# Second attention: suffix sums from high and low parts, and the scores of two heads issued together

## What was changed

The masked softplus values of a head are split, as the weights are: ScalarE copies them to `sp_hi` (rounded to the single-pass type), VectorE writes what is left to `sp_lo`, and each sum becomes four single-pass matmuls with `from_r` and `ones_r` instead of two in float32. `sp_hi` lies on the bytes of `b_l`, and `sp_lo` on those of `b_sp`, so ScalarE's wait ahead of `b_l` becomes one for the sums. GpSimd makes the two constant matrices once. The scores of heads n and n+1 are made together in the even slots; the even head takes partitions 0 to 63 of the keys and queries, the odd one 64 to 127, and each has its own bank.

```diff
+        from_r = place("from_r", [P, P], F32R)
+        ones_r = place("ones_r", [P, P], F32R)
...
-        b_l = place("b_l", [P, 2, 3 * P])
-        b_sp = place("b_sp", [P, 2, 3 * P])
+        sp_hi = place("sp_hi", [P, 2, 3 * P], F32R)
+        b_l = place("b_l", [P, 2, 3 * P], offset=at[0] - 2 * 3 * P * 4)
+        sp_lo = place("sp_lo", [P, 2, 3 * P], F32R)
+        b_sp = place("b_sp", [P, 2, 3 * P], offset=at[0] - 2 * 3 * P * 4)
...
+            nc.gpsimd.tensor_tensor(ones_r[:, :], ones[:, :], ones[:, :], ALU.mult)
+            nc.gpsimd.tensor_tensor(from_r[:, :], from_on[:, :], ones[:, :], ALU.mult).then_inc(s_const, 1)
...
                 act.wait_ge(s_z, n + 1)
                 if n >= 2:
-                    act.wait_ge(s_sp, n - 1)
+                    act.wait_ge(s_cum, n - 1)
...
                     nc.scalar.activation(b_att[:, m % 2], b_z[:, m % 2], ACT.Exp).then_inc(s_att, 1)
+                if n < H:
+                    act.wait_ge(s_spm, n + 1)
+                    nc.scalar.activation(sp_hi[:, n % 2], b_sp[:, n % 2], ACT.Copy).then_inc(s_sphi, 1)
...
                     nc.vector.tensor_tensor(b_z[:, m % 2], b_z[:, m % 2], bank[4][:, 0:SEEN],
                                             ALU.subtract).then_inc(s_arg, 1)
+                if n < H:
+                    dve.wait_ge(s_sphi, n + 1)
+                    nc.vector.tensor_tensor(sp_lo[:, n % 2], b_sp[:, n % 2], sp_hi[:, n % 2].bitcast(F32),
+                                            ALU.subtract).then_inc(s_splo, 1)
...
             def head_slot(n):
 
-                if n < H:
+                if n < H and n % 2 == 0:
                     if n >= 2:
-                        pe.wait_ge(s_zread, n - 1)
-                    z = bank[2 + n % 2]
-                    matmul(z[:, 0:T], head_part(b_kT, n, slice(0, P)), head_part(b_qT, n, slice(0, T)), start=True,
-                           stop=True)
-                    matmul(z[:, T:SEEN], head_part(b_kT, n, slice(P, T)), head_part(b_qT, n, slice(P, T)), start=True,
-                           stop=True).then_inc(s_z, 1)
+                        pe.wait_ge(s_zread, n)
+                    pair = (n, n + 1)
+                    for m in pair:
+                        matmul(bank[2 + m % 2][:, 0:T], head_part(b_kT, m, slice(0, P)),
+                               head_part(b_qT, m, slice(0, T)), start=True, stop=True)
+                    for m in pair:
+                        matmul(bank[2 + m % 2][:, T:SEEN], head_part(b_kT, m, slice(P, T)),
+                               head_part(b_qT, m, slice(P, T)), start=True, stop=True).then_inc(s_z, 1)
                 if 0 <= n - 1 < H:
                     m = n - 1
-                    pe.wait_ge(s_spm, m + 1)
+                    pe.wait_ge(s_splo, m + 1)
                     if m >= 1:
                         pe.wait_ge(s_arg, m)
                     sums = bank[4]
-                    matmul(sums[:, 0:SEEN], from_on[:, :], b_sp[:, m % 2], start=True, stop=False)
-                    matmul(sums[:, P:T], ones[:, :], b_sp[:, m % 2, T:SEEN], start=False, stop=True).then_inc(s_cum, 1)
+                    for i, part in enumerate((sp_hi, sp_lo)):
+                        matmul(sums[:, 0:SEEN], from_r[:, :], part[:, m % 2], start=i == 0, stop=False)
+                        ins = matmul(sums[:, P:T], ones_r[:, :], part[:, m % 2, T:SEEN], start=False, stop=i == 1)
+                    ins.then_inc(s_cum, 1)
```

More of the change, by code:

```diff
@@ L260, in trunk @@
         s_cum = sem("cum_made")
+        s_sphi = sem("sp_hi_made")
+        s_splo = sem("sp_lo_made")
         s_arg = sem("arg_made")
@@ L469, in _ @@
             nc.gpsimd.memset(hide[:, :], 0.0).then_inc(s_const, 1)
-            pool.wait_ge(s_const, 3)
+            nc.gpsimd.tensor_tensor(ones_r[:, :], ones[:, :], ones[:, :], ALU.mult)
+            nc.gpsimd.tensor_tensor(from_r[:, :], from_on[:, :], ones[:, :], ALU.mult).then_inc(s_const, 1)
+            pool.wait_ge(s_const, 4)
             for c0, n in ((0, T), (T, P)):
@@ L475, in _ @@
                                             channel_multiplier=-1).then_inc(s_const, 1)
-            pool.wait_ge(s_const, 7)
+            pool.wait_ge(s_const, 8)
             for i in range(H):
@@ L1078, in _ @@
             rstd_diagonal()
-            dve.wait_ge(s_const, 7)
+            dve.wait_ge(s_const, 8)
             def head_slot(n):
```

## What the kernel has to compute

```python
def stick_breaking_mixer(hn, w_qkv, w_out):
    b, s, _ = hn.shape                                   # s = 256
    qkv = (hn @ w_qkv).reshape(b, s, 3, N_HEADS, HEAD_DIM)   # 16 heads of 64
    q, k, v = qkv[:, :, 0], qkv[:, :, 1], qkv[:, :, 2]
    scale = 1.0 / math.sqrt(HEAD_DIM)
    outs = []
    for blk in range(s // BLOCK):                        # BLOCK = 128
        start = blk * BLOCK
        end = start + BLOCK
        z = jnp.einsum('bqhd,bkhd->bhqk', q[:, start:end], k[:, :end],
                       preferred_element_type=jnp.float32) * scale
        t_idx = start + jnp.arange(BLOCK)[:, None]
        s_idx = jnp.arange(end)[None, :]
        strict = s_idx < t_idx
        log_beta = jax.nn.log_sigmoid(z)
        log_1mb = jnp.where(strict, jax.nn.log_sigmoid(-z), 0.0)
        after = lax.cumsum(log_1mb, axis=3, reverse=True) - log_1mb
        att = jnp.where(strict, jnp.exp(log_beta + after), 0.0)
        outs.append(jnp.einsum('bhqk,bkhd->bqhd', att, v[:, :end].astype(jnp.float32)))
    y = jnp.concatenate(outs, axis=1)
    return y.reshape(b, s, D_ATTN).astype(hn.dtype) @ w_out
```

## Where the time went without the edit

| | before |
|---|---|
| time, median of 3 | 1742.31 us (1742.23 to 1744.11) |
| profiled execution, its own time | 1742.46 us |
| its span in the trace | 1740.6 us |
| PE busy | 1706.8 us (98%) |
| DVE busy | 1283.9 us (74%) |
| ACT busy | 1062.8 us (61%) |
| POOL busy | 66.1 us (4%) |
| granted TensorE clock, mean | 0.997 |

### Its profile

How to read it: one execution, slowest core, us unless ns; L and a number is a source line. 1 busy time by engine, 2 the same in 40 slices (tenths; PEclk the granted TensorE clock), 3 DMA queues, 4 the chain that set the end, 5 groups by cost and what they waited for, 6 DMA issues and landing times.

```text
span 1740.6 us, 25170 instructions
## 1 busy us (share of the span) xinstructions
PE 1706.8 (98%) x9677; PEld 1469.9 (84%) x9677; DVE 1283.9 (74%) x1103; ACT 1062.8 (61%) x983; POOL 66.1 (4%) x94
## 2 busy tenths in 40 slices
PE   8999999999999999999999999999999999999997
PEld 8999998799998988688888888888888888888885
DVE  6554454465544654588898898989988988998988
ACT  5343443454443555467777777777777777777775
POOL 0100000001110021000000000000000000000000
PEclk9999999999999999999999999999999999999998
DMA  9433333255555533289999999999999999999992
GB/s 344 165 122 122 122 122 122 68 193 176 193 174 195 188 110 111 85 288 371 362 356 376 353 364 372 361 364 355 372 373 352 368 374 353 366 373 363 354 379 102
DMA packets 256302, 463.91 MB, mean 267 GB/s; under 512 B 7232, under 2 KB 56416, under 8 KB 256240
## 3 DMA queue, kind: packets, MB, share of 16 engines
q1 hardware_dynamic: 254624, 457.22, 73.5%
q0 software_dynamic: 1616, 5.80, 0.9%
HBM read 460.90 MB, written 2.10 MB: 266 GB/s over the span
## 4 chain that ended last, share of the span: by engine, by line
PE 93%; ACT 3%; DVE 2%; issue 1%; DMA 0%; SPq 0%; ACTq 0%; DVEq 0%
PE bank L1314 90%; PE bank L1751 1%; DVE w_lo L835 1%; ACT w_hi L530 1%; PE bank L1501 1%; ACT g_hi L752 1%; ACT x_hi L553 0%; PE bank L1435 0%; DMA h<-in_x 0%; DVE a_s L977 0%; DVE nmax L982 0%; ACT a_pT L613 0%; PE bank L1735 0%; ACT a_s L603 0%; ACT hn L537 0%
## 5 line engine op out<-in xcount | busy, mean ns | idle before, releaser
L835 DVE TENSOR_TENSOR w_lo<-raw,w_hi 128x2048 fp32r<-128x2048 f32 x435 | 994.7, 2291 | 281.0 <-ACT w_hi L530 277.4
L530 ACT ACTIVATE w_hi<-raw 128x2048 fp32r<-128x2048 f32 x435 | 833.7, 1920 | 388.8 <-PE bank L1314 387.6
L1314 PE MATMUL bank<-w_hi,g_hi 128*128 128x512 f32 x896 | 355.2, 396 | 1.5 <-DVE g_lo L1196 1.5
L1314 PE MATMUL bank<-w_lo,g_hi 128*128 128x512 f32 x896 | 349.6, 390 | 0.0
L1314 PE MATMUL bank<-w_hi,g_lo 128*128 128x512 f32 x896 | 348.8, 389 | 0.0
L1314 PE MATMUL bank<-x_hi,w_hi 128*128 128x256 f32 x960 | 274.2, 286 | 0.1
L1314 PE MATMUL bank<-x_hi,w_lo 128*128 128x256 f32 x960 | 271.6, 283 | 0.0
L1314 PE MATMUL bank<-x_lo,w_hi 128*128 128x256 f32 x960 | 271.6, 283 | 0.0
L1314 PEld LDWEIGHTS bank<-w_lo,g_hi 128*128 128x128 f32 x896 | 168.1, 188 | 36.1
L1314 PEld LDWEIGHTS bank<-w_hi,g_hi 128*128 128x128 f32 x896 | 168.4, 188 | 34.4 <-issue 1.6
L1314 PEld LDWEIGHTS bank<-w_hi,g_lo 128*128 128x128 f32 x896 | 168.5, 188 | 33.1
(11 more groups left out here) (202 smaller groups left out, 1622.7 us busy)
## 6 DMA issues: line engine op xcount, KB each, us to landing
raw<-in_moe_w_gate_up SPq DMA_DIRECT2D x224, 1024.0 KB, 6.5
raw<-in_moe_w_down SPq DMA_DIRECT2D x112, 1024.0 KB, 5.5
raw<-in_dil_w_in SPq DMA_DIRECT2D x36, 1024.0 KB, 4.9
raw<-in_ffn_w_gate_up SPq DMA_DIRECT2D x28, 1024.0 KB, 5.1
raw<-in_ffn_w_down SPq DMA_DIRECT2D x14, 1024.0 KB, 4.9
raw<-in_sb_w_qkv SPq DMA_DIRECT2D x12, 1024.0 KB, 4.9
raw<-in_dil_w_out SPq DMA_DIRECT2D x4, 1024.0 KB, 4.8
raw<-in_sb_w_out SPq DMA_DIRECT2D x4, 1024.0 KB, 4.8
```

The costliest lines, as they stand in the source:

```text
L530: nc.scalar.activation(w_hi[:, b], raw[:, a], ACT.Copy).then_inc(s_hi, c[s_hi].step())
L835: nc.vector.tensor_tensor(w_lo[:, b], raw[:, a], w_hi[:, b].bitcast(F32), ALU.subtract).then_inc(s_split, c[s_split].step())
L1314: return nc.tensor.matmul(*a, **k)
```

## Expected

The prediction took TensorE to be the limit where the change acts. Sums 8.9 us plus pairs 3.6 us, less 3.5 us of waits, gave 9 us less: 1733.3 us, range 1727 to 1741 us.

## Timing with the edit

New time over old: 0.9968, so close to no change.

| | before | after |
|---|---|---|
| time, median | 1742.41 us (1742.23 to 1744.11) | 1736.61 us (1736.40 to 1739.25) |
| ratio, with its 95% interval | | 0.9968 [0.9956, 0.9979] |
| span of the profiled execution | 1740.6 us | 1734.7 us |
| PE busy | 1706.8 us | 1695.2 us |
| DVE busy | 1283.9 us | 1291.3 us |

A forecast was written before the change was run, and what follows sets the result against it.

The forecast's parts named there:

- TensorE is the limit, and a gain there carries to the end: Expert stage: ScalarE waits 208.8 us for TensorE, TensorE hardly for a slab (3.3 us), so savings should reach the end.
- The sums save 8.9 us, 0.55 us each: In 16 sums: four single-pass matmuls take about 0.5 us instead of 1.06 us, 8.9 us less in all.
- The pairs save 3.6 us, a third of two heads' scores: In 8 score pairs: a third of 1.7 us less the gaps, 0.45 us each; may be zero or twice that.
- the reasoning by neighbouring passes: In paired scores: one head's pass can run beside the other's where they adjoin; no trace row showed it.
- A longer way to the sums costs 3 to 4 us, 0.6 us in eight slots: TensorE waits some 0.6 us in six odd slots and perhaps two last ones, queues at times later: 3 to 4 us.
- half a unit: Ahead of the odd slot: 24 x 0.12 = 2.9 us, with one shortened slot (about 1.7 us) making 4.6 us.
- The way is scores, logarithm, mask, copy, subtraction, each at once behind the one before: Scores to sums: masked values after 4.2 us, then ScalarE copy and VectorE subtraction, about 0.5 us each, make 5.2 us.
- a way to a bad outcome, in most slots: Slab splits of 1.9 and 2.3 us delay new operations, TensorE waits over 1 us in each of 16: 1750 us; slower 0.08.
- the forecast of 9 us: Whole kernel: 8.9 + 3.6 - 3.5 = 9 us less, 1733.3 us; faster 0.80.

## Review

### Why the time fell by 5.8 us, and less than forecast

The main cause of the gain is that the scores of two heads, which use different halves of TensorE's rows, ran side by side in the time of one: 0.85 us for a pair instead of 1.7 us, 6.7 us over eight pairs. With the pairs alone the kernel took 1735.22 us against 1742.43 us, the whole gain of the change (1736.61 us) and more. The single-pass sums freed 5.5 us of TensorE, but together with the pairs their input came so late that TensorE waited it all away: 6.05 us more in gaps. With the sums alone the ratio was 0.9995 [0.9986, 1.0004], and the attention was 1.9 us shorter, with 1.5 us lost to a low clock in it.

Step by step, against what had been forecast (a slot is the place in TensorE's list where it makes the scores of one head, the sums of the head before and the values of the one before that; now the even slots have the scores of two heads and the odd ones none):

- **TensorE is the limit, and a gain there carries to the end**: right. Its chain was unbroken for 90 us before, and of the 6.2 us that the attention lost, 5.9 us are missing in the span.
- **The sums save 8.9 us, 0.55 us each**: over-sized. They went from 1.06 to 0.72 us in most slots, 5.5 us in all. I had scaled the pace of matmuls of 256 columns, 0.12 us apart. In the sums a matmul of 384 columns with high parts was followed after 0.28 us and one of 128 columns with low parts after 0.15 us, where that pace gives 0.18 and 0.06 us. Behind projection matmuls and without a wait (at 695.73 us) the first took 0.17 us and the four 0.61 us, so what runs ahead of a short group is part of its price.
- **The pairs save 3.6 us, a third of two heads' scores**: under-sized by nearly half; they saved 6.7 us. The overlap was full, in both orders tried of the four products (0.85 us for a pair with the heads alternating, 0.86 us with one head's two products ahead of the other's), so the reasoning by neighbouring passes was wrong. The Trainium skill ("TensorE: Matmul & The Clock Gate", Part 3, Packing small matmuls) says that matmuls in distinct row groups run concurrently, within a few nanoseconds of one another; the trace agrees, with the first records of both heads at 648.03 us. It also says there, under what overlaps and what doesn't, that matmuls start and end in strict program order; here the measurement decides otherwise, for with the heads issued one behind the other the odd head's first product still started with the even head's first (two records of 256 columns within 0.02 us of 649.45 us), not behind its second.
- **A longer way to the sums costs 3 to 4 us, 0.6 us in eight slots**: right in kind, under-sized at 6.05 us, and wrong in what made it. The 0.6 us was a way of 5.2 us from the scores to the sums, less 4.6 us until TensorE comes to them. Both were too short. TensorE came after 5.5 us (634.05 to 639.56 us): half a unit of 3.1 us, and an even slot of 2.4 us that had been put at 1.7 us, although the scores of two heads stand in it. By the forecast's own terms for such a slot TensorE would have come after some 5.4 us and not waited at all. The way took 6.5 us there, and 5.7 us in the slot where no slab split stood in it. In the first odd slot, where the even slot had neither sums nor values, TensorE came after 4.0 us and the way took 5.5 us. So that the forecast waits came at all, and of this order, is in part luck. TensorE waited for the low part seven times, 4.4 us (1.5 us once, 1.0 us twice, 0.2 to 0.3 us four times). A further 1.3 us came at the wait for the bank of the values, 2.29 us instead of 0.97. In the trace ScalarE, which must read the bank, had the exponential (685.75 us) and the added copy (686.18 us) ahead of it, and read the bank at 686.85 us without a pause. No run took that wait by itself: it was 1.24 us with the pairs alone, 1.7 us with the sums alone, and 1.9 us with the copy moved ahead of the exponential.
- **The way is scores, logarithm, mask, copy, subtraction, each at once behind the one before**: wrong. With GpSimd's mask left out the waits stayed, seven of them and 1.01 us in the slot where it had been 1.01; only in the first odd slot did the wait fall, from 1.52 to 0.37 us, and with it the stage by 1.2 us. The high part stands in ScalarE's list behind the exponential of the head before; that waits for VectorE's subtraction, and VectorE begins the head 0.75 us late where it is inside a 2.29 us slab split (the splits were named in the forecast only as a way to a bad outcome, in most slots; here both waits of 1.0 us stood behind one, the five others did not). With the high part ahead of the exponential, and no mask and no low part, all seven waits were gone and the stage took 103.45 us instead of 106.93, with 3.1 us of low clock still in it. That run changed three things at once, so how much each is worth was not separated; only that the mask alone is worth nothing past the first odd slot.

That the forecast came near is luck in part, for its errors leaned against each other: 3.4 us too much on the sums, 3.1 us too little on the pairs, and 2.5 us too little on the waits, which together is what the forecast of 9 us is above the 6.2 us of the stage.

The two parts also hindered each other. With the sums alone TensorE waited for the low part twice (1.0 us), with both seven times (4.4 us). With the sums alone it came to the sums of an odd slot 6.3 us after the even slot's start (636.08 to 642.36 us), with both after 5.5 us. Pairing takes the odd head's scores out of the odd slot, and these 0.85 us were what covered the way of the split. In the stage the pairs alone saved 7.35 us and both together 6.2 us: adding the sums to the pairs cost 1.2 us, 0.8 us of it by the start of the second even slot.

### What to carry to other kernels

Products that contract over at most half the rows should be issued together in the two halves: here that was worth the whole time of the second, in both orders tried. Before work on a full engine is made cheaper by splitting its input, follow the input through the lists of the other engines, in order, with what stands ahead of each new operation: here the added copy stood behind an exponential that waited for a third engine. Look, too, at what each part of a change takes away from between a producer and its consumer; a gap that one part leaves can be the cover that the other needs.

### What the runs showed of the hardware

- Two heads' float32 products in different halves of the rows took 0.85 us together, one head's 0.85 us alone. The pair took the same with the heads alternating (0.85 us) and one behind the other (0.86 us).
- The granted clock fell to the lower of the two levels in two variants: to 0.50 at 692 to 694 us with the sums alone, after a wait of 1.7 us for the bank of the values that ended at 689.90 us, and to 0.50 at 683 to 689 us with the mask and the low part left out and the copy moved, after a wait of 1.9 us in the same place that ended at 681.71 us. The kernel with both parts waited 2.29 us there and kept 1.00 (686 to 700 us). What sets it off was not settled here; it cost 1.5 and 3.1 us.
- Leaving 16 products of 1.0 us out of GpSimd changed nothing in the kernel before: 1743.89 against 1742.43 us, ratio 1.0005 [0.9996, 1.0015], and the stage took 113.11 us in both traces.
